# State-space scan in a transformer kernel: input matrix made during the network ahead, products spread over the steps, GpSimd's rests one step later

## The diff under test

The coefficients of the input matrix B are worked out by GpSimd at the end of the network ahead, after it has stored the tables, and the wide form is left in the buffer of the tables; VectorE adds one reciprocal there. C is transposed whole, eight transposes instead of 32, and ScalarE scatters it into a cleared tile. Both sets of transposes now stand before the first products. Only products 0 and 1 stay ahead of the steps; the other 26 of the 28 are spread over the 16 steps, one or two in each, and step 0 waits for the copies of u chunk 0 alone. GpSimd takes the rests belonging to a step's products after it has turned the imaginary part of the following step. On VectorE four multiplications of 512 columns become two of 1024. The list of SyncE, apart from the loads that are no longer needed and the order of the items, is as it was.

```diff
+            order = [("u", 0), ("u", 1), ("u", 2), ("g", 0), ("u", 3)] + [("g", n) for n in range(1, GATES)]
+            ITEMS = len(order)
+            at_step = [[j for j in range(2, ITEMS) if (j - 2) * SC // (ITEMS - 2) == s] for s in range(SC)]
+            step_of_last = {order[js[-1]][1]: s for s, js in enumerate(at_step)}
-            at_step = [[n for n in range(EARLY, GATES) if (n - EARLY) * SC // (GATES - EARLY) == s] for s in range(SC)]
-            step_of_last = {ns[-1]: s for s, ns in enumerate(at_step)}
...
@@ SyncE, unchanged @@
                     def store_gate(n):
                         sp.wait_ge(gated, 1 + n + 1)
                         sp.dma_start(gate_dram[n], gates[:, n % GATES_HELD, :]).then_inc(gates_stored[n % GATES_HELD], 16)
                         if n in step_of_last and step_of_last[n] + 2 < SC:
                             sp.wait_ge(rotated, 1 + step_of_last[n] + 1)
                             sp.wait_ge(im_turned, 1 + step_of_last[n] + 1)
                             load_turns(step_of_last[n] + 2)
...
                     for j in range(RING, NW):
                         sp.wait_ge(split, 1 + j - RING + 1)
                         weights(j)
                         if j >= U + 7:
                             store_gate(j - U - 7)
...
@@ GpSimd @@
-                    for j in range(U + EARLY + RING):
+                    for j in range(2 + RING):
                         split_weights(j)
                     for s in range(SC):
                         turn_imaginary(s)
-                        for n in at_step[s]:
-                            if U + n + RING < NW:
-                                split_weights(U + n + RING)
+                        for j in at_step[s - 1] if s else ():
+                            split_weights(j + RING)
+                    for j in at_step[SC - 1]:
+                        if j + RING < NW:
+                            split_weights(j + RING)
                     arm(pool, "d_")
...
+            def spread_inputs(self, pool):
...
+                pool.dma_start(b_in[:, :, :, :], s_b).then_inc(turns_stored, 16)
+                pool.memset(wide[:, :, :, :], 0.0)
...
+                for r, op in ((0, ALU.subtract), (1, ALU.add)):
+                    pool.tensor_tensor(own, b_in[:, r, :, :], cr, ALU.mult)
+                    pool.tensor_tensor(other, b_in[:, 1 - r, :, :], ci, ALU.mult)
+                    pool.drain()
+                    pool.tensor_tensor(wide[0:64, r, :, 0:16], own[0:64], other[0:64], op)
+                    pool.tensor_tensor(wide[64:P, r, :, 16:32], own[64:P], other[64:P], op)
+                    pool.drain()
...
@@ TensorE @@
-                    paired(0)
-                    for c in range(2, U):
-                        product(c, acc[:, c, :])
-                    for n in range(EARLY):
-                        gate(n)
-                    pe.wait_ge(b_wid, 2)
...
-                    pe.wait_ge(c_wid, 2)
-                    pe.wait_ge(u_ready, 5)
-                    for n in range(8):
...
+                    pe.wait_ge(c_in, 33)
+                    for r in range(2):
+                        for c in range(4):
+                            last = pe.transpose(acc[0:STATE, 2 + r, c * P:(c + 1) * P], c_in_[:, r, c, :], ident[:, :])
+                    last.then_inc(c_turned, 1)
+                    paired(0)
...
                     def inputs(s):
                         c, j = s // 4, s % 4
+                        if j == 0:
+                            pe.wait_ge(u_turned[c], 33)
...
                     for s in range(SC):
-                        for n in at_step[s]:
-                            gate(n)
+                        for j in at_step[s]:
+                            item(j)
                         pe.wait_ge(scanned, 1 + s + 1)
                         if s + 2 < SC:
                             inputs(s + 2)
...
@@ VectorE @@
-                    dve.wait_ge(c_in, 65)
-                    dve.wait_ge(shape, 4)
-                    dve.memset(work[:, 8:10, :], 0.0)
-                    numbers()
...
-                    dve.wait_ge(c_taken, 9)
                     for s in range(SC):
...
-                        dve.tensor_tensor(part[:, 1, :], im, sin, ALU.mult)
-                        dve.tensor_tensor(part[:, 0, :], re, sin, ALU.mult)
+                        both = acc[:, 2 * j:2 * j + 2, :]
+                        dve.tensor_tensor(part[:, :, :], both, sin.unsqueeze(1).to_broadcast([P, 2, SEQ]), ALU.mult)
                         dve.drain()
-                        dve.tensor_tensor(re, re, cos, ALU.mult)
-                        dve.tensor_tensor(im, im, cos, ALU.mult)
+                        dve.tensor_tensor(both, both, cos.unsqueeze(1).to_broadcast([P, 2, SEQ]), ALU.mult)
```

More of the change, by code:

```diff
@@ L67 @@
     "fd_": FFN_SEMS,
-    "t_": "loaded",
+    "t_": "loaded squares_on inverted",
     "s_": (
-        "c_in w0 w1 w2 w3 rounded split x_hi x_lo sq_a summed rooted normed chunk_mm u_ready b_wid c_wid b_turned "
-        "c_turned b_taken c_taken shape tn0 tn1 rotated bu_mm scanned y_mm y_pre gated u_turned im_on im_turned"),
+        "c_in w0 w1 w2 w3 rounded split x_hi x_lo sq_a summed rooted normed chunk_mm u_ready cleared b_turned "
+        "c_turned b_taken c_taken tn0 tn1 rotated bu_mm scanned y_mm y_pre gated ut0 ut1 ut2 ut3 im_on im_turned"),
     "d_": (
@@ L359, in _ @@
                             ahead.store_turns(pool)
+                            ahead.spread_inputs(pool)
                     @block.tensor
@@ L625, in _ @@
                             dve.reciprocal(rstd[:, :], rstd[:, :])
+                            if ahead and p == last_part:
+                                ahead.invert(dve)
                             dve.drain()
@@ L1956, in __init__ @@
                 self.spare = sb(st, "t_spare", [P, SC * self.COARSE // 2])
-                self.loaded, = sems(st, "t_")
+                self.loaded, self.squares_on, self.inverted = sems(st, "t_")
             def load(self, sp):
@@ L2013, in work @@
                 exact_exp(DT, LOG_DT)
-                tt(RE, RE, DT, ALU.mult)
+                tt(T0, RE, RE, ALU.mult)
+                tt(T1, IM, IM, ALU.mult)
+                pool.tensor_tensor(v[:, LOG_DT, :], v[:, T0, :], v[:, T1, :], ALU.add).then_inc(self.squares_on, 1)
+                tt(MAG, RE, DT, ALU.mult)
                 tt(ANG, IM, DT, ALU.mult)
-                exact_exp(MAG, RE)
+                exact_exp(MAG, MAG)
                 rounded(K, ANG, 1.0 / (2 * math.pi))
@@ L2076, in work @@
                         squares()
-                        tt(RE, PR, PI, ALU.mult)
+                        tt(DT, PR, PI, ALU.mult)
                         tt(PR, T0, T1, ALU.subtract)
-                        ts(PI, RE, 2.0, ALU.mult)
+                        ts(PI, DT, 2.0, ALU.mult)
                         unit()
@@ L2110, in store_turns, with invert, tt @@
                 pool.wait_ge(turns_stored, 16 * done)
+            def invert(self, dve):
+                dve.wait_ge(self.squares_on, 2)
+                dve.reciprocal(self.v[:, self.LOG_DT, :], self.v[:, self.LOG_DT, :]).then_inc(self.inverted, 1)
+            def spread_inputs(self, pool):
+                v, b_in, wide = self.v, self.coarse, self.fine
+                RE, IM, DEN, MAG, SIN, COS = self.RE, self.IM, self.LOG_DT, self.MAG, self.SIN, self.COS
+                NR, NI, C_RE, C_IM, T0, T1 = self.K, self.R, self.Q, self.ANG, self.T0, self.T1
+                def tt(to, x, y, op):
+                    pool.tensor_tensor(v[:, to, :], v[:, x, :], v[:, y, :], op)
+                    pool.drain()
+                pool.drain()
+                pool.dma_start(b_in[:, :, :, :], s_b).then_inc(turns_stored, 16)
+                pool.memset(wide[:, :, :, :], 0.0)
+                tt(NR, MAG, COS, ALU.mult)
+                tt(NI, MAG, SIN, ALU.mult)
+                pool.tensor_scalar(v[:, NR, :], v[:, NR, :], 1.0, None, ALU.subtract)
+                pool.drain()
+                pool.wait_ge(self.inverted, 2)
+                for to, x, y, op in ((C_RE, NR, NI, ALU.add), (C_IM, NI, NR, ALU.subtract)):
+                    tt(T0, x, RE, ALU.mult)
+                    tt(T1, y, IM, ALU.mult)
+                    tt(to, T0, T1, op)
+                    tt(to, to, DEN, ALU.mult)
+                pool.wait_ge(turns_stored, 16 * (4 * SC + 1))
+                own, other = (first_w[:, n * SC * 16:(n + 1) * SC * 16].rearrange("p (s n) -> p s n", s=SC)
+                              for n in range(2))
+                cr, ci = (v[:, n, :].unsqueeze(2).to_broadcast([P, SC, 16]) for n in (C_RE, C_IM))
+                for r, op in ((0, ALU.subtract), (1, ALU.add)):
+                    pool.tensor_tensor(own, b_in[:, r, :, :], cr, ALU.mult)
+                    pool.tensor_tensor(other, b_in[:, 1 - r, :, :], ci, ALU.mult)
+                    pool.drain()
```

(144 more changed lines are left out.)

## What the kernel has to compute

```python
def s5_scan(u, a_re, a_im, log_dt, b_re, b_im, c_re, c_im, d_skip):
    dt = jnp.exp(log_dt)[:, None]
    mag = jnp.exp(a_re * dt)
    ang = a_im * dt
    abar_re, abar_im = mag * jnp.cos(ang), mag * jnp.sin(ang)
    nr, ni = abar_re - 1.0, abar_im
    den = a_re * a_re + a_im * a_im
    coef_re = (nr * a_re + ni * a_im) / den
    coef_im = (ni * a_re - nr * a_im) / den
    bbar_re = coef_re[..., None] * b_re - coef_im[..., None] * b_im
    bbar_im = coef_re[..., None] * b_im + coef_im[..., None] * b_re
    bu_re = jnp.einsum('blgh,gph->blgp', u, bbar_re)
    bu_im = jnp.einsum('blgh,gph->blgp', u, bbar_im)
    ...  # x_t = abar * x_(t-1) + bu_t, complex, over 512 tokens
    y = einsum(x_re, c_re) - einsum(x_im, c_im) + u * d_skip
    return y

def hybrid_layer(...):
    x = x + 0.5 * swiglu_ffn(rmsnorm(x, ffn1_norm), ffn1_w_in, ffn1_w_down)
    u = rmsnorm(x, mix_norm)
    proj = u @ w_in      # split into u_ssm, q, k, v, xq and three gates of 1024
    ...
    merged = sigmoid(g_ssm) * br_ssm + sigmoid(g_attn) * br_attn + sigmoid(g_mem) * br_mem
```

## Baseline

| What | Value |
|---|---|
| median of three runs | 3579.0 us (3573.22 to 3583.48) |
| profiled execution: its own time | 3571.5 us |
| profiled execution: its span | 3569.8 us |
| PE busy | 3441.1 us (96%) |
| DVE busy | 1744.0 us (49%) |
| ACT busy | 1334.0 us (37%) |
| POOL busy | 661.9 us (19%) |

### Profiler output for the unedited kernel

How to read it: one execution, slowest core, us unless ns; L and a number is a source line. 1 busy time by engine, 2 the same in 40 slices (tenths; PEclk the granted TensorE clock), 3 DMA queues, 4 the chain that set the end, 5 groups by cost and what they waited for, 6 DMA issues and landing times. The chain is left out here.

```text
span 3569.8 us, 51631 instructions
## 1 busy us (share of the span) xinstructions
PE 3441.1 (96%) x20402; PEld 2936.3 (82%) x20402; DVE 1744.0 (49%) x2484; ACT 1334.0 (37%) x1855; POOL 661.9 (19%) x703
## 2 busy tenths in 40 slices
PE   8999999899999999999999999999989999899998
PEld 7999977799999999954668888888866677778886
DVE  5443377554434443247835444544378543544433
ACT  4332377543323332234635432443231243334321
POOL 0000122200000000001116655530045422320000
PEclk9999999999999999999999999999999999999999
DMA  4422411022222222220003233332244421322222
GB/s 169 144 87 81 147 54 53 23 94 92 87 81 103 92 84 81 77 101 24 25 30 122 106 107 128 118 114 90 81 157 145 148 65 42 148 100 102 98 85 80
DMA packets 124723, 335.97 MB, mean 94 GB/s; under 512 B 15319, under 2 KB 58583, under 8 KB 108596
## 3 DMA queue, kind: packets, MB, share of 16 engines
q1 hardware_dynamic: 120884, 324.90, 26.3%
q0 software_dynamic: 3072, 8.39, 0.6%
q10 hardware_dynamic: 640, 1.05, 0.1%
HBM read 316.36 MB, written 25.40 MB: 96 GB/s over the span
## 5 line engine op out<-in xcount | busy, mean ns | idle before, releaser
L371 PE MATMUL acc<-fb_xh,fb_wh 128*128 128x264 f32 x1408 | 287.9, 286 | 3.2 <-DVE fb_wl L554 3.2
L371 PE MATMUL acc<-fb_xl,fb_wh 128*128 128x264 f32 x1408 | 288.5, 286 | 0.0
L371 PE MATMUL acc<-fb_xh,fb_wl 128*128 128x264 f32 x1408 | 288.0, 286 | 0.0
L371 PE MATMUL acc<-fd_xh,fd_wh 128*128 128x512 f32 x704 | 275.8, 392 | 3.2 <-DVE fd_wl L554 3.2
L371 PE MATMUL acc<-fd_xh,fd_wl 128*128 128x512 f32 x704 | 274.8, 390 | 0.0
L371 PE MATMUL acc<-fd_xl,fd_wh 128*128 128x512 f32 x704 | 274.7, 390 | 0.0
L446 ACT ACTIVATE fb_wh<-fb_raw 128x2048 fp32r<-128x2048 f32 (+1 forms) x74 | 124.7, 1685 | 284.6 <-PE acc L430 172.2
L371 PEld LDWEIGHTS acc<-fb_xh,fb_wh 128*128 128x128 f32 x1408 | 219.9, 189 | 3.6 <-DVE fb_wl L554 3.5
L371 PEld LDWEIGHTS acc<-fb_xl,fb_wh 128*128 128x128 f32 x1408 | 219.3, 189 | 0.0
L371 PEld LDWEIGHTS acc<-fb_xh,fb_wl 128*128 128x128 f32 x1408 | 219.1, 189 | 0.0
L549 DVE TENSOR_TENSOR fd_wl<-fd_raw,fd_wh 128x2048 fp32r<-128x2048 f32 (+1 forms) x74 | 153.9, 2080 | 131.9 <-ACT fd_wh L446 130.8
(11 more groups left out here) (568 smaller groups left out, 9124.0 us busy)
## 6 DMA issues: line engine op xcount, KB each, us to landing
fb_raw<-wi_dram SPq DMA_DIRECT2D x42, 1024.0 KB, 4.7
fd_raw<-wi_dram SPq DMA_DIRECT2D x42, 1024.0 KB, 4.7
fb_raw<-wo_dram SPq DMA_DIRECT2D x32, 704.0 KB, 4.0
fd_raw<-wo_dram SPq DMA_DIRECT2D x32, 704.0 KB, 4.0
fa_raw<-wi_dram SPq DMA_DIRECT2D x20, 1024.0 KB, 4.7
ff_raw<-wi_dram SPq DMA_DIRECT2D x20, 1024.0 KB, 4.7
fa_raw<-a_qkv_dram SPq DMA_DIRECT2D x24, 512.0 KB, 4.0
m_raw<-gate_w_dram SPq DMA_DIRECT2D x24, 512.0 KB, 3.5
```

The lines of the kernel that those rows point to most:

```text
L371: last = pe.matmul(acc[:, up_base(p, b) + 2 * a + q, 0:w], x[:, k, a, :], part[:, k, t0:t0 + w], start=k == 0 and part is xh and x is wv, ...
```

## A guess before measuring

TensorE was taken to bound the kernel as a whole, VectorE the scan. Steps of 7 x 9.5 + 8 x 15.3 + 17.7 + 3 made 210 us against 172: 38 lost, 27 won, forecast 3590 us, range 3564 to 3602.

## On the chip

Slower: a run takes 0.78% more time than it did.

The changed kernel takes 3605.6 us (3598.16 to 3610.72, four runs) against 3577.2 us (3573.22 to 3583.48, four runs) for the kernel before: a ratio of 1.0078, 95% interval 1.0062 to 1.0095. The profiled executions span 3596.4 and 3569.8 us.

What follows compares the result with a forecast made beforehand.

Steps and rivals of the forecast that it cites:

- VectorE sets the pace of the steps: In the scan: VectorE is the bound, a step undisturbed by GpSimd taking 9.5 us from start to start.
- TensorE has room for the added products: In the scan: 26 products instead of 22 add 22 us to TensorE's 160, about 182 in all.
- the prediction's other way: In the scan: loads land in time, TensorE sets the pace at 182 us, kernel 3562 us; 0.21 for faster by over 0.3%.
- the head shrinks by 27 us: Before the first step: less work stands ahead of it, so it starts near 2624 instead of 2651.1, 27 us earlier.
- the half copies of u chunk 0: In the head: step 0 needs only u chunk 0 and these copies; no time of their own was given.
- nine tables come late: In the steps: nine table loads are gated by a weight load waiting for a later rest, the first behind two rests.
- a step with a late table takes 15.3 us, and the first 17.7: In the steps: start to start 15.3 us instead of 9.5 in eight steps, and 17.7 in the one behind two rests.
- the 5.0 us from the end of the rest to the table: In a delayed step: 3.6 us landing, taken as 5.0 from rest to table because two other transfers go ahead.
- The time to the end of the rest: In a delayed step: the rest that gates the table ends 10.3 us after the step's start.
- The sum: Over the scan: steps and last outputs take 210 us against 172, 38 lost, with 27 won at the head.
- the landing of 3.6 us: In SyncE's queue: a table lands 3.6 us after its issue, as profiled in the kernel before.

## Looking back

### Why the direction was right and the size was not

The main cause of the measured outcome: a table load sits in SyncE's list behind a weight load that waits for a rest on GpSimd (the part of a weight that GpSimd splits off), and the change moved that rest behind the turn of the following step. So in nine of the 16 steps VectorE stood still for its table, 68.7 us in all, and that is more than the 23.4 us that the head of the scan (the work between the network ahead and the first step) gave back. With the rests put back and all else kept, the kernel took 3567.5 us instead of 3605.6; with the gate store and the table one weight load earlier in SyncE's list and the rests kept late, 3560.7 us; with the late rests as the only change to the kernel before, 3600.3 us against 3578.2.

The prediction had the kernel at 3590 us, and slower with a chance of only 0.46. Point by point, what it said and what was measured:

- That VectorE sets the pace of the steps and TensorE has room for the added products: held. With the gate store and the table one weight load earlier, TensorE set the pace: from the first step to the start of the last outputs it was 180.6 us, TensorE busy 176.7 of it, where the prediction had reckoned about 182. The kernel then took 3560.7 us, and the prediction's other way, with all tables in time, had said 3562. With tables late the same stretch took 221.4 us (2626.73 to 2848.14), 41 us more than TensorE had needed.
- That the head shrinks by 27 us: 23.4 measured. The first step was put near 2624 and began at 2626.7, and the network ahead had ended 1.0 us earlier. TensorE waited 4.1 us for the half copies of u chunk 0, which the prediction names and gives no time of their own, and its first short matmuls after that wait took 1.2 us each, where the same kind took 0.7 in the kernel before.
- That nine tables come late through the order of the rests: held exactly. Nine waits stand in the trace, at steps 2, 3, 5, 6, 8, 10, 11, 13 and 14, each of them two behind a step with two products.
- That a step with a late table takes 15.3 us, and the first 17.7: this is the step of the prediction that failed, and in it one term, the 5.0 us from the end of the rest to the table. The first such step of the scan took 18.8 us, and the other eight took 17.0 on average (16.4 to 19.1). The time to the end of the rest was right: 10.3 us reckoned, 10.1 measured in the step that starts at 2654.91. The 5.0 us behind it were 6.4 there (2665.0 to 2671.35) and 8.9 in the longest. Eight times 1.7 and once 1.1 make 14.7 us.
- The sum was 38 lost and 27 won, 11 us slower; measured were 51.9 lost and 23.4 won, 28.5 slower. Of the 17.5 us between 11 and 28.5 the mis-sized delay is 14.7 and the head 3.6; the terms left over give 0.8 back. The predicted range ended at 3602 us, and the kernel took 3605.6.

What went wrong in that term: the landing of 3.6 us is a median from a kernel in which the table was issued 2.2 to 8.7 us behind the weight load ahead of it, and only the gate store went 0.4 us ahead. Gated by one event they leave together, 512 KB of weights and 256 KB of gate ahead of the table's 512 KB. The table is then issued 0.9 us or more behind that event, and the nine late ones were in use 5.0 to 7.2 us after their issue, 5.7 on average. An allowance of 1.4 us on top of the 3.6 was too little for both. With the table issued first, behind the same event, the nine were in use 4.0 us after their issue on average, the eight delayed steps took 14.0 us instead of 17.0, and the kernel took 3578.2 us, 27 us less. The Trainium skill's page "DMA: Bandwidth & Descriptors", section "Queues, rings and completion order", says that on each DMA engine the descriptors of one ring are consumed in ring order. The trace agrees: a table behind two transfers took 5.7 us from issue to use, and 4.0 ahead of them.

What the later rests can win was there: VectorE's waits for GpSimd's turn fell from 16.4 to 1.1 us. It was 15 us of waits removed against 69 made.

### What to carry to other kernels

When work on one engine is put off, follow its semaphore to everyone who waits for it, and through in-order lists to what stands behind the waiter: here the rest gated a weight load, and the weight load gated a table that has nothing to do with it. Put the transfer that the critical engine needs ahead of those that have time, and take its landing time from a stretch where as many bytes stand ahead of it as will stand there after the change. A spreading of work that costs time may be right all the same: with the gate stores and their tables one weight load earlier in the list, the same spreading was faster than the kernel before by 0.5% (3560.7 against 3578.2 us).

### What the runs showed that was not expected

TensorE was busy longer for the same products where it was made to wait. From the first step to the start of the last outputs it was busy 191.2 us in the changed kernel, at a granted clock of 0.90; with the gate store and the table one weight load earlier, 176.7 us at 0.97. The first matmuls of the inputs, after a wait of 4.1 us, took 1.2 us at a granted clock of 0.50, the lower of the two levels (1.2 GHz). In the kernel before they came right behind the transposes and took 0.7 us at 1.00, the higher level (2.4 GHz). The rows, two of the changed kernel and one of the kernel before (stretch, length, PE, PEld, DVE, ACT, POOL, PEclk, DMA share, GB/s):

```profile
2626.70:2848.14 221.44, 191.20 (x738) 129.91 (x737) 142.79 (x163) 40.71 (x52) 95.50 (x56) 0.90 0.36 118
2624.60:2626.60 2.00, 1.98 (x8) 0.53 (x8) 0.00 (x0) 0.00 (x0) 1.96 (x1) 0.50 1.08 270
...
2649.80:2651.40 1.60, 1.60 (x11) 0.62 (x9) 0.28 (x1) 0.31 (x2) 0.00 (x0) 1.00 0.02 8
```

In the steps VectorE was late anyway, so no cost of this shows there. In the head 0.9 of the 3.6 us went there: from the first of these matmuls to the first step it took 2.1 us (2624.62 to 2626.73) against 1.2 before (2649.89 to 2651.12).

One multiplication of 1024 columns on VectorE took 1.23 us, where two of 512 in the kernel before took 0.69 each and started 0.61 apart: the two joinings won about 0.1 us of a step (9.41 against 9.54 us from start to start of the first step; no run tests them alone).
